# First mixture of experts: own weight slots for each tile's first chunk, loop heads moved to a fetch block, narrow tiles of 76 columns

### Which function is being tuned?

```python
def swiglu(u, wg, wu, wd):
    return (jax.nn.silu(u @ wg) * (u @ wu)) @ wd

def moe_swiglu(u, w_router, wg, wu, wd):
    ...
    logits = (xf @ w_router).astype(F32)
    vals, idx = lax.top_k(logits, TOP_K_EXPERTS)
    w = jax.nn.softmax(vals, axis=-1)
    gate = jnp.sum(jax.nn.one_hot(idx, N_EXPERTS, dtype=F32) * w[..., None], axis=1)
    y = jnp.zeros_like(xf)
    for e in range(N_EXPERTS):
        y = y + gate[:, e:e + 1].astype(xf.dtype) * swiglu(xf, wg[e], wu[e], wd[e])
```

### What does the change do?

The first chunk of every tile gets three ring slots (and six semaphores) of its own, and the remaining six chunks share the old three. The queue then fetches the next tile's first chunk right after the last chunk of the current tile, without waiting for that chunk's use. All six slots now belong to the mixture, so the second block's weights follow after the last tile's fetches. The body of a chunk is written twice on TensorE: once ahead of the chunk loop, and once inside it. Both tile loops start at the head of a block of the instruction fetch. Narrow tiles have 76 columns instead of 80, so a tile with 77 to 80 tokens becomes a wide one. One scalar minimum is added to the plan of the second mixture, and semaphores that a mixture doesn't use are no longer made.

```diff
@@ -216,6 +216,8 @@
                 self.selg, self.v = sem(f"{tag}_scatter_ready"), sem(f"{tag}_vector_steps")
                 self.slots = []
                 self.land = [sem(f"{tag}_landed{i}") for i in range(nland)]
+                self.first_slots = []
+                self.first_land = [sem(f"{tag}_first_landed{i}") for i in range(6)] if N != HD else []
                 self.tab = tab
                 flat = uT.rearrange("p a n -> p (a n)")
                 self.xg = flat[:, 0:KT * N].rearrange("p (k n) -> p k n", k=KT)
@@ -224,13 +226,16 @@
                 self.sums = ar(0, KT * N).rearrange("p (k n) -> p k n", k=KT)
                 self.pick = score[:, 0:NT, 0:N]
                 self.selG = prob[:, 0, :]
...
-        mix = [Mix("m1", E1, F1, 96, 6, posi[:, 0:64], 80), Mix("m2", E2, F2, 64, 6, posi[:, 64:64 + 4 * TABLE + 3], 0)]
+                self.tr = sem(f"{tag}_transposed")
+                if N == HD:
+                    self.gB, self.uB = sem(f"{tag}_odd_gates_done"), sem(f"{tag}_odd_ups_done")
+                    self.ht, self.odd = sem(f"{tag}_hidden_turned"), sem(f"{tag}_odd_slot_free")
+                else:
+                    self.ua = sem(f"{tag}_ups_of_three_done")
+                    self.clA, self.clV = sem(f"{tag}_cleared_low"), sem(f"{tag}_cleared_high")
+                    self.ytA, self.ytV = sem(f"{tag}_sums_low"), sem(f"{tag}_sums_high")
+
+        mix = [Mix("m1", E1, F1, 96, 6, posi[:, 0:64], 76), Mix("m2", E2, F2, 64, 6, posi[:, 64:64 + 4 * TABLE + 3], 0)]
         by_token = sq.rearrange("p a n -> p (a n)").rearrange("p (t n) -> p t n", t=NT)
         res = sem("results")
         act_took = sem("act_took"); dve_took = sem("dve_took")
@@ -363,6 +368,7 @@
         for n in range(2):
             add_cols(f"bout.{n}", A["b_w_out"], 512 * n, 512 * n + 512)
         BEFORE_MOE1 = len(stream)
+        mix[0].first_slots = [next_slot() for _ in range(3)]
         mix[0].slots = [next_slot() for _ in range(3)]
         HELD = next_slot()
         for n in range(2):
@@ -794,9 +800,6 @@
             def first_mixture():
                 M = mix[0]
                 N, CH = M.N, M.CH
-                wg, wu = (slot_view(M.slots[r], KT, 512) for r in range(2))
-                wd = slot_view(M.slots[2], 4, D)
-
                 def block(out, w, x, c0, **kw):
 
                     for hc in range(2):
@@ -804,45 +807,50 @@
                     return mm
 
                 pe.wait_ge(s_tab, 1)
+                def chunk(n, W, slots, land, count, cleared=None):
+                    wg, wu, wd = (slot_view(x, *d) for x, d in zip(slots, ((KT, 512), (KT, 512), (4, D))))
+                    for k in range(KT):
+                        if k % 4 == 0:
+                            pe.wait_ge(land[k // 4], count)
+                        for f in range(4):
+                            mm = block(lambda r: psum[r:r + HD, 0, N * f:N * f + W], wg[:, k, :], M.xg[:, k, 0:W], P * f,
+                                       start=(k == 0 and f == 0), stop=(k == KT - 1))
+                        if k % 4 == 3:
+                            mm.then_inc(M.g, 1)
+                    for k in range(KT):
+                        if k % 4 == 0:
+                            pe.wait_ge(land[2 + k // 4], count)
+                        for f in range(3):
+                            mm = block(lambda r: psum[r:r + HD, 1, N * f:N * f + W], wu[:, k, :], M.xg[:, k, 0:W], P * f,
+                                       start=(k == 0 and f == 0), stop=(k == KT - 1))
+                    mm.then_inc(M.ua, 1)
+                    pe.wait_ge(M.sg, n + 1)
+                    for k in range(KT):
+                        mm = block(lambda r: psum[r:r + HD, 0, 4 * N:4 * N + W], wu[:, k, :], M.xg[:, k, 0:W], P * 3,
+                                   start=(k == 0), stop=(k == KT - 1))
+                        if k % 4 == 3:
+                            mm.then_inc(M.u, 1)
+                    if cleared is not None:
+                        pe.wait_ge(M.clA, cleared)
+                        pe.wait_ge(M.clV, cleared)
+                    for f in range(4):
+                        if f in (0, 3):
+                            pe.wait_ge(M.hid, n * 2 + (1 if f == 0 else 2))
+                        if f % 2 == 0:
+                            pe.wait_ge(land[4 + f // 2], count)
+                        for k in range(KT):
+                            mm = block(lambda r: psum[r:r + HD, 2 + k // 4, N * (k % 4):N * (k % 4) + W], wd[:, f, :],
+                                       M.hidden[:, 0, N * f:N * f + W], P * k, start=False, stop=False)
+                        if f % 2:
+                            mm.then_inc(M.dn, 1)
+
                 def tile(q, W):
                     pe.wait_ge(M.xgA, q + 1)
                     pe.wait_ge(M.xgV, q + 1)
                     pe.matmul(psum[:, 1, 511:512], zeros[:], zeros[:, 0:1], start=True, stop=True, skip_group_check=True)
-                    with pe.Fori(0, CH) as c:
-                        n = q * CH + c
...
+                    chunk(q * CH, W, M.first_slots, M.first_land, q * 16 + 16, q + 1)
+                    with pe.Fori(1, CH) as c:
+                        chunk(q * CH + c, W, M.slots, M.land, (q * (CH - 1) + c) * 16)
                     pe.wait_ge(M.sel, q + 2)
                     gather(M)
                     pe.wait_ge(M.ytA, q + 1)
@@ -863,9 +871,9 @@
 
                 last = pe.value_load(M.tab[0:1, TABLE:TABLE + 1], min_val=0, max_val=TABLE - 2)
                 wide = pe.value_load(M.tab[0:1, TABLE + 1:TABLE + 2], min_val=1, max_val=TABLE - 2)
-                with pe.Fori(0, wide) as q:
+                with nc.Fori(0, wide, engines=(mybir.EngineType.PE,), head_slot={mybir.EngineType.PE: 0}) as q:
                     tile(q, N)
-                with pe.Fori(wide, last + 1) as q:
+                with nc.Fori(wide, last + 1, engines=(mybir.EngineType.PE,), head_slot={mybir.EngineType.PE: 0}) as q:
                     tile(q, M.few)
 
...
+                V(ts(total, total, float(2 * (R - 1)), None, ALU.min))
                 V(ts(low[:, 2:E2], load, 2.0, total, ALU.mult, ALU.is_ge))
                 dve.wait_ge(M.gath, 1)
                 inputs(M)
@@ -2605,13 +2614,12 @@
                 load(n)
             WEIGHTS = ("moe_w_gate", "moe_w_up", "moe_w_down")
 
-            def granule(e, c, i):
-
-                M = mix[0]
+            def granule(e, c, i, slots, land):
+
                 r, j = i // 2, i % 2
                 w = A[WEIGHTS[r]][bass.ds(e, 1)][:, c, :, SLOT // 2 * j:SLOT // 2 * j + SLOT // 2]
-                dst = ring[:, M.slots[r], SLOT // 2 * j:SLOT // 2 * j + SLOT // 2]
-                sp.dma_start(dst, w.rearrange("e p n -> p (e n)")).then_inc(M.land[i], 16)
+                dst = ring[:, slots[r], SLOT // 2 * j:SLOT // 2 * j + SLOT // 2]
+                sp.dma_start(dst, w.rearrange("e p n -> p (e n)")).then_inc(land[i], 16)
 
             def granule_used(q, c, i):
 
@@ -2620,32 +2628,38 @@
 
             M = mix[0]
             CH = M.CH
-            for i in range(6):
-                if i % 2 == 0:
-                    sp.wait_ge(*freed[occupant[M.slots[i // 2]]])
-                granule(0, 0, i)
-            for n in names[BEFORE_MOE1:AFTER_MOE1]:
-                load(n)
+            for c, slots, landed_in in ((0, M.first_slots, M.first_land), (1, M.slots, M.land)):
+                for i in range(6):
+                    if i % 2 == 0:
+                        sp.wait_ge(*freed[occupant[slots[i // 2]]])
+                    granule(0, c, i, slots, landed_in)
             sp.wait_ge(s_tab, 1)
             last = sp.value_load(M.tab[0:1, TABLE:TABLE + 1], min_val=0, max_val=TABLE - 2)
             with sp.Fori(0, last) as q:
                 e = sp.value_load(M.tab[0:1, bass.ds(q, 1)], min_val=0, max_val=E1 - 1)
-                for c in range(CH - 1):
+                for c in range(1, CH - 1):
                     for i in range(6):
                         sp.wait_ge(*granule_used(q, c, i))
-                        granule(e, c + 1, i)
+                        granule(e, c + 1, i, M.slots, M.land)
                 e = sp.value_load(M.tab[0:1, bass.ds(q + 1, 1)], min_val=0, max_val=E1 - 1)
                 for i in range(6):
+                    sp.wait_ge(*granule_used(q, 0, i))
+                    granule(e, 0, i, M.first_slots, M.first_land)
+                for i in range(6):
                     sp.wait_ge(*granule_used(q, CH - 1, i))
-                    granule(e, 0, i)
+                    granule(e, 1, i, M.slots, M.land)
             e = sp.value_load(M.tab[0:1, bass.ds(last, 1)], min_val=0, max_val=E1 - 1)
-            for c in range(CH - 1):
+            for c in range(1, CH - 1):
                 for i in range(6):
                     sp.wait_ge(*granule_used(last, c, i))
-                    granule(e, c + 1, i)
+                    granule(e, c + 1, i, M.slots, M.land)
             for r in range(3):
```

(4 more changed lines are left out.)

### What did one profiled run look like?

The page is one execution under the profiler, slowest core; times in us unless marked ns, Lnnn a source line. Parts: engine busy times, 40 slices in busy tenths (PEclk is TensorE's granted clock), DMA queues, the critical chain, the costliest instruction groups (busy, mean ns, idle before and its releaser), DMA issues.

```text
span 2027.6 us, 71150 instructions
## 1 busy us (share of the span) xinstructions
PE 1904.2 (94%) x32806; PEld 1681.0 (83%) x32807; DVE 577.5 (28%) x1346; ACT 440.5 (22%) x873; POOL 42.3 (2%) x73
## 2 busy tenths in 40 slices
PE   7979999999999999999999999999999999678898
PEld 4868888878658999999999999999998878557676
DVE  2877733342552301010010101010102353611122
ACT  3351000043563211111010111111112332311112
POOL 0000000000011000000000000000000000100010
PEclk8989999999899999999999999999999999898899
DMA  9717878734564798989999999999997212187995
GB/s 396 275 45 304 353 310 327 294 133 170 205 269 176 312 395 338 396 346 390 422 391 422 395 422 401 422 390 422 395 422 316 83 42 95 59 339 300 430 427 237
DMA packets 68332, 621.66 MB, mean 307 GB/s; under 512 B 7584, under 2 KB 7840, under 8 KB 8480
## 3 DMA queue, kind: packets, MB, share of 16 engines
q1 hardware_dynamic: 62496, 541.65, 66.2%
q0 software_dynamic: 5184, 75.50, 8.9%
q10 hardware_dynamic: 576, 3.42, 0.4%
HBM read 619.50 MB, written 1.05 MB: 306 GB/s over the span
## 4 chain that ended last, share of the span: by engine, by line
PE 73%; DMA 19%; DVE 4%; ACT 2%; issue 1%; POOLq 0%; DVEq 0%; SPq 0%; POOL 0%; ACTq 0%
PE psum L803 26%; DMA ring<-in_moe_w_up 14%; PE psum L574 10%; DMA ring<-in_w_up 4%; PE psum L673 4%; PE psum L690 4%; PE psum L699 4%; PE psum L881 4%; PE psum L789 2%; PE psum L939 2%; PE psum L528 1%; PE psum L1342 1%; PE psum L858 1%; PE psum L553 1%; PE psum L584 1%; PE psum L628 1%
## 5 line engine op out<-in xcount | busy, mean ns | idle before, releaser
L803 PE MATMUL psum<-uT,ring 128*64 128x80 f32 (+1 forms) x14336 | 546.2, 237 | 18.3 <-DMA ring<-in_moe_w_up 14.2
L803 PEld LDWEIGHTS psum<-uT,ring 128*64 128x64 f32 x14336 | 527.5, 137 | 33.1 <-DMA ring<-in_moe_w_up 22.9
L803 PE MATMUL psum<-arena,ring 128*64 128x80 f32 (+1 forms) x7168 | 269.7, 236 | 1.5 <-issue 1.4
L803 PEld LDWEIGHTS psum<-arena,ring 128*64 128x64 f32 x7168 | 264.0, 137 | 1.7 <-issue 1.7
L1991 DVE TENSOR_TENSOR arena<-arena,psum 128x288 f32<-128x288 f32 x56 | 25.4, 454 | 692.0 <-PE psum L803 692.0
L1550 ACT ACTIVATE arena<-psum 128x384 f32<-128x384 f32 x56 | 27.5, 492 | 664.7 <-PE psum L803 664.7
L881 PEld LDWEIGHTS psum<-ring,uT 128*32 128x32 f32 x3584 | 105.8, 116 | 37.7 <-DMA ring<-in_w_up 15.5
L881 PE MATMUL psum<-ring,uT 128*32 128x128 f32 x3584 | 111.9, 288 | 25.8 <-DMA ring<-in_w_up 13.3
L1817 DVE SCALAR_TENSOR_TENSOR arena<-ring,cact,arena 128x512 f32<-128x512 f32 x168 | 126.2, 751 | 5.7
L574 PE MATMUL psum<-uT,ring 128*128 128x256 f32 (+1 forms) x496 | 112.2, 388 | 1.8 <-ACT uT L1428 1.8
L574 PEld LDWEIGHTS psum<-uT,ring 128*128 128x128 f32 (+1 forms) x496 | 95.0, 193 | 17.7 <-issue 3.4
(11 more groups left out here) (495 smaller groups left out, 1768.0 us busy)
## 6 DMA issues: line engine op xcount, KB each, us to landing
ring<-in_moe_w_gate SPq DMA_DIRECT2D x112, 1024.0 KB, 10.4
ring<-in_moe_w_up SPq DMA_DIRECT2D x112, 1024.0 KB, 9.9
ring<-in_moe_w_down SPq DMA_DIRECT2D x112, 1024.0 KB, 11.4
ring<-in_w_ada.0 SPq DMA_DIRECT2D x12, 2048.0 KB, 17.2
ring<-in_w_ada.1 SPq DMA_DIRECT2D x12, 2048.0 KB, 14.4
ring<-in_w_ada SPq DMA_DIRECT2D x12, 2048.0 KB, 9.9
ring<-in_w_gate POOLq DMA_DIRECT2D x12, 2048.0 KB, 10.4
ring<-in_w_up POOLq DMA_DIRECT2D x12, 2048.0 KB, 11.9
```

The costliest lines, as they stand in the source:

```text
L803: mm = pe.matmul(out(HD * hc), w[:, c0 + HD * hc:c0 + HD * hc + HD], x, skip_group_check=True, **kw)
```

### How long did it take before?

| what | value |
|---|---|
| median of 3 runs | 2032.01 us (2026.92 to 2036.31) |
| the profiled execution | 2029.28 us, span 2027.6 us |
| TensorE busy | 1904.2 us (94%) |
| DMA, mean over the span | 307 GB/s, 621.66 MB |
| DMA queue q8, kind instruction | 56 packets, 0.92 MB |
| wide tiles (2), first matmul of the first to first matmul of the narrow ones | 668.64 to 907.27 us |
| one chunk of a wide tile (starts at 851.36 and 867.20 us) | 15.84 us |
| narrow tiles (6), first matmul to the end of the last one's chunks | 907.27 to 1547.57 us |
| first matmul on the second block's weights (L1173) | 1561.67 us |

### Faster or slower?

Faster: a run takes 0.55% less time than it did.

The changed kernel takes 2023.14 us (median of 20 runs, 2009.78 to 2033.25) against 2034.01 us of the kernel before in the same sessions: a ratio of 0.9945, 95% interval 0.9932 to 0.9959, or 11 us (8 to 14) less. The profiled execution took 2023.37 us, its span is 2021.7 us.

The account below looks back on a forecast made before the run. Weight DMA bounds narrow tiles, TensorE wide ones. The narrow stretch falls from 640.3 to about 613 us, 27 less; code costs 3 to 6 back, net about 23: 2009 us, between 2001 and 2024.

Parts of the forecast that it names:

- DMA sets the narrow tiles' pace: Narrow tiles: chunks wait for up weights and start 14.91 us apart; DMA needs 104.4 us per tile, TensorE 97.
- the queue then runs at its full rate without a pause: Narrow stretch: with six slots the queue keeps going through each tile's end, chunks following at 14.91 us.
- 40 chunks follow at 14.91 us: Narrow stretch after the first tile's third chunk is fetched: 40 chunks at DMA pace, 596 us.
- the sum: Narrow stretch: 12.7 + 2 us to the third chunk's fetch, 596 us, 2 us of matmuls; about 613 against 640.3.
- The code's price: First narrow tile: TensorE's waits for its own instructions, with the chunk written twice in both loops, cost 3 to 6 us.
- narrower columns give almost nothing: Narrow tiles at 76 columns: TensorE needs only 97 us per tile, under DMA's 104.4, so almost no gain.
- The strongest way to a slower time: Longer tile body fetched again each tile, and two experts turning wide: about 2045 us; chance of slower 0.07.
- the other half of that fear: Two experts with 77 to 80 tokens turn wide, taking 119.3 instead of 104.4 us.
- The second block's later weights: After the last narrow tile: 4 MB takes 10 us, and TensorE reaches them 14 us after the last chunk.

### Why was the prediction right in its direction and wrong in size?

The forecast was 2009 us, 23 us less, in 2001 to 2024; measured were 11 us less, 2023.14 us. Below, the stretch is the time from the first matmul of the narrow tiles to the gather behind the last of them, and the rest is the remainder of the execution.

**The main cause of the gain** is that the fetches of the narrow tiles no longer stand still at the tile's end. With the new slots the next tile's first chunk, and then its second, are fetched through the gather and scatter: the first 14 us of a tile move 422 GB/s instead of 324. Over two executions before and four after, the stretch took 638.3 and 625.8 us on average, 12.5 us less, of which 10.9 lie in tiles 2 to 6, while the rest stayed (1392.4 and 1393.2 us). With the slots and aligned heads but 80 columns, the kernel took 2026.88 us (ratio 0.9971, 0.9953 to 0.9989); with 76 columns alone 2032.89 us (ratio 1.000), no change. Aligned heads alone were not run; before the change TensorE waited for code only in the first narrow tile, 2.5 us, so they can hardly be the source.

**That DMA sets the narrow tiles' pace was right.** The forecast took 7 x 14.91 = 104.4 us as a tile's least time. With 3.4 us of matmuls left out of each narrow tile, tiles 2 to 6 still took 104.3 to 104.4 us each.

**That the queue then runs at its full rate without a pause was the step that failed.** The prediction said that from the third chunk of the first narrow tile "40 chunks follow at 14.91 us". That put the stretch at 613 us and, with 4.5 for code, at 617.5; it was 625.8 on average. Of these 8.3 us, 3.5 lie in tiles 2 to 6 (525.5 us in sum, forecast 522) and 4.8 in the first (100.3 us, forecast 91 + 4.5). Another 2 us of the missing gain come from the base: the kernel before needs 638.3 us on average of two executions, and the profile that the sum started from had 640.3. The last 1.5 us or so lie between the means of these few executions and the medians.

In tiles 2 to 6 there is still a place where the queue has nearly caught up and the third chunk's granules are fetched one at a time, as TensorE frees the second chunk's. There the rate is 420 GB/s in one execution of the changed kernel, with all five tiles at 104.4 us, and 365 in another, with tiles up to 106.2 us. Why it differs between executions of one program stays open: in the tile compared the fetch was issued 23.55 us after the gather's start in both.

In the first narrow tile the queue comes to rest, because the wide tiles before it are bound by TensorE. The windows of the profiled execution there (last column GB/s), the issue of the third chunk's first granules in the queue's timeline, and TensorE's first wait for weights in this tile:

```profile
918.00:930.00 12.00, 11.66 (x344) 11.40 (x341) 0.45 (x1) 1.77 (x2) 0.00 (x0) 1.00 0.55 193
930.00:942.00 12.00, 10.05 (x292) 9.74 (x293) 0.26 (x1) 0.64 (x2) 0.00 (x0) 1.00 1.00 367
```
```profile
924.07 2.42 SPq L2622 DMA_DIRECT2D ring<-in_moe_w_gate  x2
```
```profile
955.92 2.85 PE L806 MATMUL psum<-uT,ring 128*64 128x76 f32 x80 [0.41 <-DMA ring<-in_moe_w_up]
```

The forecast let 422 GB/s begin 14.7 us after the tile's first matmul (906.99 us); the fetch was issued at 17.1, 2.4 us later. From there to 955.92, when the second half of the fourth chunk's up weights is there, ten granules (10.5 MB) took 31.85 us, where 422 GB/s needs 24.9: 7.0 us more. Of these 9.4 us about 4.5 are the code's waits in the first two chunks, which the forecast had priced (that such waits lengthen the tile in full is shown below). The other 4.9 are the refill, an estimate from these rows: the forecast took the full rate for granted where granules come nearly one at a time. The 12 us at 367 instead of 422 cost 1.6 us; the time from issue to full flow, which the sum left out, was not measured by itself. In its table of measured transfers the Trainium skill ("DMA: Bandwidth & Descriptors", section Bandwidth) gives 341 GB/s for a transfer of 1 MB and 425 for 16 MB, issued there from GpSimd. In this first tile the trace agrees: 367 where granules of 1 MB come nearly one at a time, 422 where many are queued; the 420 in one execution's later tile does not fit it.

**The code's price was right in size.** It was put at 3 to 6 us in the first narrow tile; its first two chunks ran 4.5 us late (29.88 us instead of 25.34). With the first narrow tile in a loop of its own, so that a second tile met new code, that tile's first two chunks ran 6.7 us late, and it took 111.5 us instead of 104.3 to 105.8.

**The columns.** That narrower columns give almost nothing held for them alone. Beside the slots another 4 us are likely (2026.88 us with 80 columns, 2023.14 with 76), but not shown clear of the noise.

**The strongest way to a slower time was real, and the change guards against it.** The prediction feared that the longer tile body would be fetched again in every tile, together with two narrow tiles turning wide; it put that at about 2045 us, without showing the sum, and gave a slower time a chance of 0.07. With the loops' heads left where they fall, and no tile turned wide, the kernel takes 2090.45 us (ratio 1.0284): TensorE waits 8 to 9 us at each jump back to the narrow loop's head and 18 us more within the tiles (3.1 with aligned heads, all in the first), and fetches 44 more packets of code. So the aligned heads are no detail beside the slots: without them the change costs 56 us instead of saving 11. With aligned heads one narrow loop costs seven packets of about 16 KB (70 instead of 63 when the first narrow tile had a loop of its own), and no later tile waits for code. The Trainium skill ("Runtime: NRT & Kernel Launch", section Instruction fetch mechanics) gives TensorE 128 KiB of instruction memory, refilled in 16 KiB blocks; the packets of about 16 KB agree with the size of a block. The same section says that only two blocks are held and that a branch outside them stalls; with aligned heads the trace shows no wait at the jump back over seven blocks, and the measurement decides. No narrow tile became wide, so the other half of that fear didn't come.

**The second block's later weights cost nothing**, as forecast: TensorE's first matmuls on them start without a wait for DMA, 15.7 us after the last narrow chunk (1535.01 to 1550.68):

```profile
1550.68 7.07 PE L1181 MATMUL psum<-arena,ring 128*128 128x256 f32 x32
```

### What carries over to other kernels?

Where a queue is the limit, look for what it loses at the ends of tiles, give that at most back, and count the refill at the rate of the few transfers in flight there rather than at the rate of the full queue. When a loop's body is copied to gain such a buffer, first ask whether the loop still stays in the engine's instruction memory: here the place of the loops' heads was worth 67 us, six times the gain. And take the base from more than one execution when the expected gain is near one per cent: a stretch of 640 us moved by 4 us before and by 7 us after, with nothing edited.

### What did the runs show of the hardware that was not expected?

A loop over seven blocks of code of about 16 KB (70 packets instead of 63 with one such loop more) ran again without any wait for code when its head lay at the start of a block. With its head left free the narrow loop waited 8 to 9 us at each jump back, and the wide loop, whose head was left free too, did not. With the same program and the same moment of issue in the tile, the DMA moved 365 GB/s over 12 us in one execution and 420 in another. And a wait for code costs more than itself: in the kernel with unaligned heads the granted clock was 0.77 in the 12 us in which TensorE stood still for 8.42 us and 0.81 in the next 12, a mix of the two levels of 1.2 and 2.4 GHz, so that 256 matmul records of the first chunk took 10.64 us instead of 8.65 (in the windows the third column from the end is the granted clock):

```profile
1019.00:1031.00 12.00, 3.58 (x17) 2.85 (x17) 2.71 (x9) 1.57 (x2) 0.00 (x0) 0.77 1.02 421
1031.00:1043.00 12.00, 12.00 (x292) 11.98 (x294) 0.71 (x2) 1.77 (x2) 0.00 (x0) 0.81 0.61 252
1043.00:1055.00 12.00, 11.53 (x351) 11.37 (x345) 0.45 (x1) 1.77 (x2) 0.00 (x0) 1.00 0.45 149
```
